# Output biases of all experts as one product per pass, and loads in halves at both ends of the expert stream

**Profile.** The page is one execution under the profiler, slowest core; times in us unless marked ns, Lnnn a source line. Parts: engine busy times, 40 slices in busy tenths (PEclk is TensorE's granted clock), DMA queues, the critical chain, the costliest instruction groups (busy, mean ns, idle before and its releaser), DMA issues.

```text
span 1187.1 us, 14447 instructions
## 1 busy us (share of the span) xinstructions
PE 1152.2 (97%) x5828; PEld 502.5 (42%) x5828; DVE 285.9 (24%) x741; ACT 217.6 (18%) x454; POOL 33.4 (3%) x70
## 2 busy tenths in 40 slices
PE   7999999999999999999999999999999999999996
PEld 6874877753333333333333333333333333333332
DVE  1368666662111111111111111111111111111122
ACT  1345654411111111111111111111111111111112
POOL 1000222100000000000000000000000000000000
PEclk9999999999999999999999999999999999999998
DMA  8525202599999999999999999999999999999994
GB/s 336 194 97 199 90 1 78 203 343 409 402 425 429 426 430 427 430 427 430 428 428 428 428 428 428 429 428 429 428 428 430 428 430 426 428 426 428 427 427 179
DMA packets 34753, 430.82 MB, mean 363 GB/s; under 512 B 3990, under 2 KB 4166, under 8 KB 8476
## 3 DMA queue, kind: packets, MB, share of 16 engines
q1 hardware_dynamic: 33468, 428.14, 85.9%
q0 software_dynamic: 528, 1.02, 0.3%
q10 hardware_dynamic: 720, 1.15, 0.3%
HBM read 429.23 MB, written 1.06 MB: 362 GB/s over the span
## 4 chain that ended last, share of the span: by engine, by line
PE 83%; DMA 8%; DVE 6%; ACT 2%; issue 1%; POOLq 0%; POOL 0%; DVEq 0%; SPq 0%; ACTq 0%
PE bank L1447 33%; PE bank L1462 18%; DMA pool<-in_exp_w 7%; PE bank L1031 5%; PE bank L1421 5%; PE bank L1041 3%; PE bank L1498 2%; PE bank L1331 2%; PE bank L1433 2%; PE bank L1490 2%; DVE pool L2140 2%; DVE pool L2135 2%; DVE pool L2137 1%; PE bank L1415 1%; PE bank L1206 1%; PE bank L1221 1%
## 5 line engine op out<-in xcount | busy, mean ns | idle before, releaser
L1447 PE MATMUL bank<-ring,pool 128*64 128x512 f32 x1216 | 272.0, 594 | 0.6 <-DMA ring<-in_exp_w 0.6
L1447 PE MATMUL bank<-pool 128*64 128x512 f32 x832 | 187.7, 594 | 2.1 <-DMA pool<-in_exp_w 1.3
L1447 PEld LDWEIGHTS bank<-ring,pool 128*64 128x64 f32 x1216 | 85.7, 137 | 178.1 <-issue 174.4
L1462 PE MATMUL bank<-ring,pool 128*64 128x512 f32 x604 | 135.7, 595 | 1.2 <-DMA ring<-in_exp_w 1.2
L2121 DVE TENSOR_SCALAR pool<-pool 128x128 f32<-128x128 f32 x64 | 19.4, 346 | 427.2 <-PE bank L1447 427.2
L1447 PEld LDWEIGHTS bank<-pool 128*64 128x64 f32 x832 | 58.5, 137 | 123.5 <-issue 118.8
L922 ACT ACTIVATE pool<-pool 128x512 f32<-128x512 f32 x32 | 20.2, 632 | 458.1 <-DVE pool L2133 458.1
L1462 PE MATMUL bank<-pool 128*64 128x512 f32 x420 | 95.1, 595 | 0.7 <-DMA pool<-in_exp_w 0.7
L2133 DVE TENSOR_SCALAR pool<-bank 128x512 f32<-128x512 f32 x32 | 22.1, 692 | 301.3 <-PE bank L1447 301.3
L1462 PEld LDWEIGHTS bank<-ring,pool 128*64 128x64 f32 x604 | 41.8, 137 | 92.1 <-issue 89.2
L1031 PE MATMUL bank<-pool,ring 128*128 128x256 f32 x272 | 61.2, 387 | 6.9 <-DMA ring<-in_w_in_C 6.9
(11 more groups left out here) (307 smaller groups left out, 932.2 us busy)
## 6 DMA issues: line engine op xcount, KB each, us to landing
ring<-in_exp_w SPq DMA_DIRECT2D x113, 2048.0 KB, 27.8
pool<-in_exp_w SPq DMA_DIRECT2D x75, 2048.0 KB, 29.7
pool<-in_exp_w SPq DMA_DIRECT2D x5, 1024.0 KB, 8.7
ring<-in_w_out SPq DMA_DIRECT2D x2, 2048.0 KB, 7.8
ring<-in_w_in_A SPq DMA_DIRECT2D x1, 2048.0 KB, 13.3
ring<-in_w_in_B SPq DMA_DIRECT2D x1, 2048.0 KB, 7.6
ring<-in_w_in_D SPq DMA_DIRECT2D x1, 2048.0 KB, 13.3
ring<-in_w_in_H SPq DMA_DIRECT2D x1, 2048.0 KB, 7.9
```

The source lines that it names most:

```text
L1447: last = mm(bank[4 + g][hp, :], lhs, row(k % 2)[:, o:o + 512], start=False, stop=(k == KD - 1), skip_group_check=(k < 2))
L1462: last = mm(bank[b][SLOTS * hf:SLOTS * hf + SLOTS, :], hidden[:, k % 4, SLOTS * (k // 4):SLOTS * (k // 4) + SLOTS], w[:, 512 * hf:512 * hf ...
```

**Starting point.**

| what | value |
| --- | --- |
| time, median of 3 runs | 1189.48 us (1188.77 to 1189.75) |
| the profiled execution: own time, span | 1188.94 us, 1187.1 us |
| PE busy | 1152.2 us (97%) |
| DVE, ACT, POOL busy | 285.9, 217.6, 33.4 us |
| moved by DMA | 430.82 MB, mean 363 GB/s |
| L1447 matmuls (first layer), 1216 + 832 records | 272.0 + 187.7 us |
| L1462 matmuls (second layer), 604 + 420 records | 135.7 + 95.1 us |
| L1498 matmuls (output biases), 128 records | 34.4 us |
| L1433 matmuls (first layer's biases), 256 records | 59.3 us |

**Reference program.**

```python
def _moe(x, router_w, router_b, w1, b1, w2, b2):
    ...
    logits = (xf @ router_w).astype(jnp.float32) + router_b
    top_v, top_i = lax.top_k(logits, TOP_K)
    gate = jax.nn.softmax(top_v, axis=-1)
    ...
    def expert_block(args):
        xb, e = args
        hdn = xb @ w1[e] + b1[e]
        g_, u_ = hdn[:, :D_FF], hdn[:, D_FF:]
        g_ = jnp.minimum(g_, SWIGLU_LIMIT)
        u_ = jnp.clip(u_, -SWIGLU_LIMIT, SWIGLU_LIMIT)
        return ((u_ + 1.0) * (g_ * jax.nn.sigmoid(g_ * SWIGLU_ALPHA))) @ w2[e] + b2[e]
    ...
```

**Patch.** The output biases leave the expert's loop: at the start of a pass the gates of all tokens are turned into a table (experts x tokens, times 1/passes), and behind the loop one group of products adds gates times biases to the four sums; the second layer then starts its accumulation itself. The loop runs thirty experts instead of twenty-five, and FIXED_E moves with it. At the start of the stream the fifteenth piece of the stream is also loaded in halves, the first as soon as half of its buffer's piece is used (the eleventh already was); at the end the pieces of the last second layers come in parts, and TensorE combines between the two parts of the second-to-last one. The counting products are issued ahead of the first half's residual; some semaphores are merged, the row selector loses the output biases' rows, and the sign change of the router's maximum moves behind the mask.

```diff
@@ -29,7 +29,7 @@
 LOADS = 19
-FIXED_E = 25
+FIXED_E = 30
 MAXPASS = S // SLOTS
@@ -303,6 +303,7 @@
         esel = view(carve(SLOTS), SLOTS)
+        all_gT = (kst[:, C_ONES:C_ONES + P], hot[:, 0:P])
         gsel = view(carve(NCH * P), NCH, P)
...
@@ -599,21 +598,30 @@
                 sp.dma_start(w2b[0][:, 2:4], ew2[e][q - 4][:, 2:4]).then_inc(s_buf[0], 16)
-                first = NBUF + 1
+                for n in range(NBUF + 1, NBUF + 4):
+                    used(it0, n - NBUF)
+                    load(n, *stream[n])
+                e, q = stream[NBUF + 4]
+                sp.wait_ge(s_w1h, half0 + 1)
+                sp.dma_start(w1b[4][:, 0], ew1[e][q][:, 0]).then_inc(s_row[1], 16)
+                used(it0, 4)
+                sp.dma_start(w1b[4][:, 1], ew1[e][q][:, 1]).then_inc(s_buf[4], 16)
+                first = NBUF + 5
                 per, rounds = 6 * GROUP, (6 * FIXED_E - first) // (6 * GROUP)
                 with sp.Fori(0, rounds) as g:
-                    for j in range(1, per + 1):
+                    for j in range(5, per + 5):
                         used(it0 + g * GROUP + j // 6, j % 6)
...
                     e, q = stream[n]
-                    if n == len(stream) - 1:
-                        for i, rows in enumerate((slice(0, 2), slice(2, 3), slice(3, 4))):
-                            sp.dma_start(w2b[n % NBUF][:, rows], ew2[e][q - 4][:, rows]).then_inc(s_row[i], 16)
-                    elif (e, q) == (FIXED_E, 5):
-                        sp.dma_start(w2b[n % NBUF][:, 0:3], ew2[e][1][:, 0:3]).then_inc(s_buf[n % NBUF], 16)
+                    parts = {(NE - 2, 5): ((s_buf[n % NBUF], 0, 2), (s_row[1], 2, 3)),
+                             (NE - 1, 4): ((s_buf[n % NBUF], 0, 2), (s_row[2], 2, 4)),
+                             (NE - 1, 5): ((s_row[0], 0, 2), (s_row[3], 2, 3), (s_row[4], 3, 4))}
+                    if (e, q) in parts:
+                        for signal, r0, r1 in parts[e, q]:
+                            sp.dma_start(w2b[n % NBUF][:, r0:r1], ew2[e][q - 4][:, r0:r1]).then_inc(signal, 16)
                     else:
@@ -637,7 +645,8 @@
                 sp.dma_start(bias[NE * g:NE * g + NE], t["exp_b1"][0][:, F * g:F * g + F]).then_inc(s_bias, 16)
-            sp.dma_start(bias[2 * NE:3 * NE], t["exp_b2"][0]).then_inc(s_bias, 16)
+            for g in (2, 3):
+                sp.dma_start(bias[NE * g:NE * g + NE], t["exp_b2"][0]).then_inc(s_bias, 16)
             load(5, 0, 5)
@@ -661,7 +670,7 @@
                         load(n, *stream[n])
-                    weight_stream(p * NE, p * (FIXED_E // GROUP) + 1)
+                    weight_stream(p * NE, p * (2 * FIXED_E // GROUP) + 1)
@@ -931,6 +940,13 @@
+            def all_gates_turned(p):
+
+                act.wait_ge(s_gpt, p + 1)
+                for c in range(NCH):
+                    last = A(all_gT[c][2 * NE:], bank[6][2 * NE:, P * c:P * c + P], ACT.Copy, scale=small[2 * NE:, 13:14])
+                last.then_inc(s_gpe, 1)
+
             def hidden_turned(it, dst, read=None):
@@ -954,6 +970,7 @@
                 tokens(p * NE)
+                all_gates_turned(p)
                 with act.Fori(0, NE - 2) as e:
@@ -1389,14 +1406,14 @@
-            pe.wait_ge(s_al, 1)
-            residual(0)
             place, base_of_c1 = (bank[6][:, NE * i:NE * i + NE] for i in range(2))
...
             mm(total, ones, msk[:, 0], start=True, stop=False)
+            pe.wait_ge(s_al, 1)
+            residual(0)
             pe.wait_ge(s_msk, 2)
@@ -1456,19 +1473,23 @@
-            def w2_row(k, hidden, b, w, stop):
+            def w2_row(k, hidden, b, w):
...
                               hidden[:, k % 4, SLOTS * (k // 4):SLOTS * (k // 4) + SLOTS],
-                              w[:, 512 * hf:512 * hf + 512], start=False, stop=stop)
+                              w[:, 512 * hf:512 * hf + 512], start=(k == 0), stop=(k == KD - 1))
                 return last
-            def second_layer_half(h, loaded, hidden, b):
+            def second_layer_half(h, loaded, hidden, b, half_used=False, rest=None):
...
                 for j in range(4):
-                    last = w2_row(4 * h + j, hidden, b, row(j), 4 * h + j == KD - 1)
+                    if j == 2 and rest is not None:
+                        pe.wait_ge(s_row[1], rest)
+                    last = w2_row(4 * h + j, hidden, b, row(j))
+                    if j == 1 and half_used:
+                        last.then_inc(s_w1h, 1)
                 last.then_inc(s_w2, 1)
@@ -1490,21 +1511,28 @@
-            def out_biases(it, b):
+            def next_biases(it):
                 pe.wait_ge(s_esel, it + 2)
-                gp = slice(2 * NE, 3 * NE)
-                for hf in range(2):
-                    mm(bank[b][SLOTS * hf:SLOTS * hf + SLOTS, :], esel[gp], bias[gp, 512 * hf:512 * hf + 512], start=True,
-                       stop=False)
-
-            def all_biases(it):
-
-                pe.wait_ge(s_gtev, it + 1)
-                out_biases(it, 6)
                 bias_rows((1,))
...
                 bias_rows((0,)).then_inc(s_esu, 1)
+
+            def turn_all_gates():
+
+                pe.wait_ge(s_moe, 2)
+                for c in range(NCH):
+                    for g in (2, 3):
+                        last = mm(bank[6][NE * g:NE * g + NE, P * c:P * c + P], gatex[:, c, 0:NE], ident, start=True, stop=True)
+                last.then_inc(s_gpt, 1)
+
+            def all_out_biases():
+
+                for c in range(NCH):
+                    for hf in range(2):
+                        gp = slice(NE * (2 + hf), NE * (3 + hf))
+                        mm(bank[2 * c + hf][:, :], all_gT[c][gp], bias[gp, 512 * hf:512 * hf + 512], start=False, stop=False,
+                           skip_group_check=True)
@@ -1513,8 +1541,8 @@
                     n = nth[m, q]
-                    if n == NBUF and lead is not None:
-                        pe.wait_ge(s_row[0], lead)
+                    if lead is not None and n in (NBUF, NBUF + 4):
+                        pe.wait_ge(s_row[n // 4 % 2], lead)
                     pe.wait_ge(s_buf[n % NBUF], base + (16 * (n // NBUF) + 16))
@@ -1522,17 +1550,20 @@
-            def expert(it, loaded, half_used=False):
+            def expert(it, loaded, p, half_used):
...
                 gather_next(it + 1)
+                if half_used:
+                    pe.wait_ge(s_gpe, p + 1)
                 turn_gates(it, 6)
...
                 gather_turn(it + 2)
-                all_biases(it)
-                for h in range(2):
-                    second_layer_half(h, loaded, hT, 6)
+                next_biases(it)
+                pe.wait_ge(s_gtev, it + 1)
+                second_layer_half(0, loaded, hT, 6, half_used)
+                second_layer_half(1, loaded, hT, 6)
@@ -1543,30 +1574,35 @@
                 gather_turn(a + 2)
-                all_biases(a)
+                next_biases(a)
                 pe.wait_ge(s_xs, b + 1)
                 first_layer(of_b, None)
+                pe.wait_ge(s_gtev, a + 1)
                 second_layer_half(0, of_a, hT, 6)
...
                 turn_gates(b, 7)
-                out_biases(b, 5)
-                second_layer_half(1, of_a, hT, 6)
+                second_layer_half(1, of_a, hT, 6, rest=p * 32 + 32)
                 pe.wait_ge(s_htev, b + 1)
-                second_layer_half(0, of_b, xs, 5)
+                row = of_b(4)
+                for j in range(2):
+                    w2_row(j, xs, 5, row(j))
                 pe.wait_ge(s_yev, a + 2)
...
                 combine(1, False, last_to=s_comb)
+                pe.wait_ge(s_row[2], p * 16 + 16)
+                for j in range(2, 4):
+                    last = w2_row(j, xs, 5, row(j))
+                last.then_inc(s_w2, 1)
                 w = w2b[nth[NE - 1, 5] % NBUF]
-                for i, rows in enumerate(((0, 1), (2,), (3,))):
+                for i, rows in ((0, (0, 1)), (3, (2,)), (4, (3,))):
                     pe.wait_ge(s_row[i], p * 16 + 16 if i else p * 32 + 32)
                     for j in rows:
-                        last = w2_row(4 + j, xs, 5, w[:, j], j == 3)
+                        last = w2_row(4 + j, xs, 5, w[:, j])
                 last.then_inc(s_w2, 1)
...
             residual(1)
-            pe.wait_ge(s_bias, 48)
-            pe.wait_ge(s_zero, 1)
+            pe.wait_ge(s_bias, 64)
             pe.wait_ge(s_moe, 1)
@@ -1576,11 +1612,11 @@
                 gather_turn(p * NE + 1)
+                turn_all_gates()
                 with pe.Fori(0, FIXED_E // GROUP) as g:
                     for m in range(GROUP):
-                        expert(p * NE + g * GROUP + m, pieces_of(None, m, base + g * (16 * ROUNDS), p * 32 + 16), m == 0)
-                for e in range(FIXED_E, NE - 2):
-                    expert(p * NE + e, pieces_of(e, e, base))
+                        expert(p * NE + g * GROUP + m, pieces_of(None, m, base + g * (16 * ROUNDS), p * 32 + 16), p, m == 0)
```

(46 more changed lines are left out.)

**After the run.** The kernel needs nearly the same time, 0.21% more.

| | before | after |
| --- | --- | --- |
| time, median of 12 runs | 1189.42 us (1188.60 to 1192.07) | 1192.44 us (1189.17 to 1194.00) |
| ratio after / before | | 1.0021, 95% interval 1.0011 to 1.0030 |
| the profiled execution: own time, span | 1188.94, 1187.1 us | 1189.17, 1187.4 us |
| PE busy, records | 1152.2 us, 5828 | 1154.8 us, 5716 |

Forecast were 1185.4 us and a gain; the kernel became slower by 0.2%. Both kernels scatter by 3.5 to 5 us from run to run, and the profiled execution of after was its fastest; so the two traces say where time went, and the ratios over many runs say how much.

A forecast was written before the change was run, and what follows sets the result against it. The prediction took the stream of expert weights, with DMA full at 429 GB/s, to bound the kernel. It summed 1.6 us at the start and 2.45 us at the end to 4.05 us: 1185.4 us, range 1182.8 to 1188.2.

The forecast's parts named there:

- The stream of expert weights sets the time: Expert loop: DMA is full at 429 GB/s, 29.3 us for an expert's 12.58 MB, against TensorE's 28.06 us.
- The output-bias products, 1.07 us an expert, come off TensorE: Expert loop: some 34 us removed from an engine with slack over the stream; almost nothing reaches the end.
- nearly 3 us sooner: Stream start: next request goes out earlier by 1.07 us of bias products and a quarter of the 7.02 us second layer.
- The products once per pass cost nothing: End of the kernel: the turned gates and the products once per pass cost nothing there.
- The start, 1.6 us: Stream start: 1.0 + 1.0 us of stream lost while DMA waits for free buffers; 1.6 us counted back.
- The end, 2.45 us: Second-to-last piece: with half of it TensorE starts 1 MB, 2.45 us, sooner; the rest follows without a wait.
- The rival, a lower clock or a slower stream among the experts: TensorE's granted clock falls or the stream loses 3 of 429 GB/s, 6 us: 1191 us; same 0.14, slower 0.07.

**Why the prediction was wrong.**

The main cause of the outcome is the move of the kept weights (those of one expert that are loaded ahead of the stream) from expert 25 to expert 30, which the prediction did not price at all. With the kept weights back at expert 25, the changed kernel went from 1191.57 to 1188.63 us on one chip (ratio to before 1.0010 to 0.9983). On a second chip, where in both kernels the order of the counting products was also as before, it went from 1190.47 to 1187.59 us (1.0001 to 0.9974). That is 2.9 us twice, 0.27% of the time, and in neither pair do the intervals overlap. It is as much as all the rest of the change gains (0.17% and 0.26%), and half of the distance from the forecast (0.34% faster) to the result (0.21% slower).

1. *The stream of expert weights sets the time.* Right, but taken too simply. TensorE (28.0 us an expert) and the stream (29.3 us) are so near each other that the end is set by one piece: the one for which its landing plus all TensorE work behind it is greatest. Before, TensorE's last wait was for the second-to-last piece, which it began at 1165.32. The prediction took it that this would still be so after the change, and counted what halves do there.

2. *The step that failed: the place of the kept weights.* They are one piece and a quarter, 2.6 MB that need not come through the stream when their expert runs. At expert 25 they bring all pieces of experts 25 to 29 forward. At expert 30 these pieces land later. In the kernel before, the last first-layer piece of expert 29 was begun at 1101.33 (chain of waits):

```profile
1101.33 3.68 PE bank L1447 x16
```

   In the two traces of the changed kernel it was begun at 1105.40 and 1106.37 us, 4.1 and 5.0 us later (6.1 us by bytes at 429 GB/s). From it TensorE has 69.65 us of unbroken work, to 1175.05. The later pieces have come when they are needed, and the halves at the end have nothing to shorten. In the old kernel the constant alone gives 1.0005 (0.9994 to 1.0017) and moves the stall in the same way, to 1105.96: it is not that the move is dear in itself; it takes away the gain of the others.

   The traces hold a finer measure of these 6.1 us. A load tells of its landing by sixteen completion signals, and TensorE goes on after the last. The first signal for this piece came at 1098.12 before and at 1104.07 in the old kernel with the constant alone, 5.95 us later. In the changed kernel it came at 1103.08 with the kept weights at 30, and at 1096.95 with them at 25 and the counting order as before, 6.1 us between them. TensorE's starts moved by less than that, since the last signals came between 1.84 and 4.16 us after the first.

3. *The output-bias products, 1.07 us an expert, come off TensorE.* Mis-sized: their removal gives nothing in the loop. In the timeline of TensorE in the kernel before (start us, us, what) they run beside the biases of the first layer:

```profile
293.61 0.65 PE L1498 MATMUL bank<-pool 32*64 32x512 f32 x2
293.62 0.65 PE L1433 MATMUL bank<-pool 32*64 32x512 f32 x2
294.09 0.59 PE L1498 MATMUL bank<-pool 32*64 32x512 f32 x2
294.11 1.40 PE L1433 MATMUL bank<-pool 32*64 32x512 f32 x6
295.44 1.08 PE L1462 MATMUL bank<-ring,pool 128*64 128x512 f32 x4
```

   After the change the eight records of the first layer's biases alone fill the same time:

```profile
293.79 1.90 PE L1450 MATMUL bank<-pool 32*64 32x512 f32 x8
295.62 3.65 PE L1479 MATMUL bank<-ring,pool 128*64 128x512 f32 x16
```

   From the first bias product to the second layer it is 1.83 us in both. The 0.07 us by which an expert became shorter lie elsewhere: TensorE waits that much less for VectorE's last step ahead of turning the hidden values (the weight load there stood idle 0.28 instead of 0.35 us). The two groups of bias products use other rows of the array, 32 each. The Trainium skill, "TensorE: Matmul & The Clock Gate", Part 3 (Packing small matmuls), says that the array can be addressed in tiles of 32 by 32, and that small products in different tiles run concurrently; the starts 0.01 us apart agree. At the end of the stream the prediction gave this term no weight. But the 1.6 us of the start rested partly on it, as the next request was to go out nearly 3 us sooner, 1.07 us of that by these products.

4. *The products once per pass cost nothing.* Wrong where the stall now is. They take 1.92 us of TensorE alone, and they stand behind the last stall. With these products left out, the trace has 67.59 instead of 69.66 us from the stall to the end of the products. In time the difference was 1.35 us by the medians (1191.57 to 1190.22 us), inside the intervals. Against this, the output-bias products of the last expert, which stood alone before for 1.00 us, are gone. Net it is 0.92 us: behind the same stall the old kernel with only the constant at 30 has 68.73 us of work, the changed kernel 69.65.

5. *The start, 1.6 us.* The loads in halves did fill part of the hole of the DMA: 419 GB/s in both windows from 285 to 315 us, instead of 401 and 399, but 420 and 404 in the second trace of the changed kernel. With the kept weights back at 25 and the counting order as before (421 and 407 GB/s), the last first-layer piece of expert 29 was begun at 1101.15 us instead of 1101.33: 0.2 us of 1.6. The first of its sixteen signals came 1.17 us sooner (1096.95 against 1098.12), their mean 0.8 us, and the last only 0.19 us: they were spread over 4.16 us, before over 3.17. So most of what the stream won was lost to the last signals. What spreads them is not shown.

6. *The end, 2.45 us (TensorE starts on the second-to-last piece when its first half is there).* Mis-sized, and its sum is partly luck. The timeline of TensorE before (in brackets: idle time ahead, and what ended it):

```profile
1155.43 3.65 PE L1462 MATMUL bank<-ring,pool 128*64 128x512 f32 x16 [1.23 <-DMA ring<-in_exp_w]
...
1159.91 1.07 PE L1498 MATMUL bank<-pool 32*64 32x512 f32 x4
1160.92 3.66 PE L1462 MATMUL bank<-ring,pool 128*64 128x512 f32 x16
1165.32 3.65 PE L1462 MATMUL bank<-pool 128*64 128x512 f32 x16 [0.74 <-DMA pool<-in_exp_w]
```

   TensorE stood idle ahead of this piece for only 0.74 us and was at work until then, so a half that lands 2.45 us sooner could not start it 2.45 us sooner. With the kept weights back at expert 25 and the counting order as before, the products end at 1172.48 instead of 1174.50, 2.02 us sooner. Of these, 0.74 us are that wait, and 1.00 us are the last expert's output-bias products (L1498 in the lines), which the prediction had put at nothing here; without the halves, the wait would have grown by as much (worked out from these lines, not run). The remaining 0.3 us are not assigned. The last wait is then for a piece of expert 30, begun at 1155.38 (before: 1155.43), with 17.1 us of work behind it.

7. *The rival, a lower clock or a slower stream among the experts.* Neither is in the traces of the changed kernel: 427 and 428 GB/s from 300 to 900 us (before: 427 and 429), and a granted clock of 1.00 there. The time landed near the rival's 1191 us for another reason.

So the parts that gain, measured without the move, are worth 0.17% to 0.26%, less than the 0.34% forecast, and the move gives back 0.27%. Why the changed kernel is then 0.1 to 0.2% slower, and not merely equal, is not settled to the last tenth. The old kernel with the constant alone is at 1.0005, and the net 0.92 us of bias products would add 0.0008. Beyond that stand the order in which the counting products and the first residual are issued (0.0009 in both comparisons, each inside its interval) and the two measurements of the changed kernel, 1.0021 and 1.0010, which differ by as much.

**What to carry to other kernels.**

Where a load stream and an engine need nearly the same time, write down for each piece its landing plus the engine's work behind it: the greatest sum is the end, and anything that delays other pieces, such as moving data kept on chip to a later consumer, can make another piece the greatest. Before a product is counted as saved, look in the timeline whether it ran beside another one. Before an earlier landing is counted in full, look how long the engine stood idle for it. Work that is lifted out of a loop is free only if it lands ahead of the last stall.

**What the runs showed of the hardware.**

Ahead of the experts TensorE's granted clock fell to its lower level (0.50, 1.2 of 2.4 GHz) in some profiled executions and not in others of nearly the same program. With the kept piece back at 25 it was 0.50 from 266 to 270 us, with only the first residual put back ahead of the counting products from 266 to 268 us, and without the output-bias products it was 0.56 and 0.59 in the windows from 266 to 270 us. It stayed at 1.00 there in the kernel before, with or without its constant changed, in both executions of the changed kernel and with kept piece and residual both put back. Just before, the engine had run eight records of products of 32 columns and four of transposes, waited 0.69 us for ScalarE and run eight more of 32 columns, in all of them. The residual of four records, where all of it fell there, took 3.66 and 3.76 us instead of 1.96.

The first expert's first layer began at 277.36, 276.47 and 275.63 us in the three executions with such a fall, and from 274.11 to 274.49 in the five without. Two of the three ended late: with the kept piece at 25 the products ended at 1175.93 us with the fall and, with the order as before, at 1172.48 us without it; with only the first residual put back they ended at 1178.31, against 1176.02 in the second trace of the changed kernel. The third, without the output-bias products, did not: it took 1188.55 us, less than its median of 1190.22.

The sixteen completion signals of one 2 MB load do not come together. For the last first-layer piece of expert 29 they were spread over 1.84 to 4.16 us in the eight traces. In the two traces of the changed kernel the first signal came at 1103.08 and 1103.09 us, the last at 1105.36 and 1106.33: the whole difference in TensorE's start on this piece (1105.40 and 1106.37) is one of the spread. How much of the scatter of 3.5 to 5 us the two effects explain was not counted.
